# A hybrid decoder layer in fp32: reordered seams between stages, and attention with both heads' scores side by side

## The chip, the cores and the metric

The kernel runs on one core of one Trainium2 chip. The metric is device time of one launch in microseconds, median of several runs. TensorE is called PE below, its weight loads PEld, VectorE DVE, ScalarE ACT, GpSimd POOL, SyncE SP.

## The reference

One step of one layer for a prompt of 512 tokens and a sample group of 8 sequences with one token each, 520 columns in all, model width 1024, fp32:

- `x = x + 1/2 SwiGLU_1(rmsnorm(x))`, hidden width 2816.
- `h = rmsnorm(x)`, `u = h @ w_in`, whose columns are three gates (3 x 1024), z and xBC of an SSD branch (1024 and 1536), 16 dt, three parts of a short convolution (3 x 512), and q, k, v of a stick-breaking attention (3 x 512).
- Branch A, Mamba-2 SSD: 16 heads of 64, state 128, two B/C groups, causal convolution of width 4, chunks of 128 tokens. Within a chunk the decayed products of C and B are applied to x; chunk states are carried on; then `silu(z)` and a grouped norm.
- Branch B: gated convolution of width 3.
- Branch C, 8 heads of 64 with normed q and k: `z = q.k / 8 + bias`; `keep = -softplus(z)` under a strictly causal mask; the weight of key j for query i is `exp(log_sigmoid(z_ij) + sum of keep over the keys between j and i)`; the weights multiply v. The sample tokens attend to 512 cached positions in 4 pages each.
- `m = sum_i sigmoid(gate_i) * (y_i @ w_proj_i)`, `x = x + m @ w_out`, then a second half SwiGLU.

Outputs are both groups' y, the new k and v, the SSD states and the tails of both convolutions.

## The kernel before

Activations lie transposed: 128 model dimensions on the partitions, 520 tokens along the free axis, cut into two halves of 260 for PE. Dense work is done in units. A unit is 128 output columns over up to 8 tiles of 128 of the contraction (one for each k): SP loads its fp32 weights (512 KB) into one of four `stage` slots (`load_unit`); ACT rounds them to the fp32r format (`round_unit`, L418, into `w_hi`); DVE subtracts to get the remainder (`rest_unit`, L423, into `w_lo`); PE multiplies hi by hi, hi by lo and lo by hi (`multiply_unit`, L442), 48 matmuls of 128x260. `w_hi` and `w_lo` have two slots, so a unit is rounded only when the unit two before it is done. Its result lies in two PSUM banks, 0 and 1 or 2 and 3 in turn (`acc`), and DVE evacuates it. Other PSUM work shares banks 4 to 7.

Each engine runs its own program in the order written; semaphores connect them (`wait_ge`, `then_inc`). A `Signal` is a semaphore raised once at the start by SP, so that loops can wait on a turn before the first. There are 36 of these. The stages in order, and what the change touches:

- Start: SP raises the semaphores (L498 to L502) and then loads norms, x and the first weights. ACT and DVE split x and units 0 and 1; PE does units 0 and 1 interleaved by k, with the first statistics (`first_stats`, L1611) ahead of the last k. Unit 2 is rounded in the first turn of `ffn_a` (L669, L953), when unit 0 is done.
- First FFN, then the dt unit.
- Attention loop (L1644 for PE, L708 for ACT, L1018 for DVE): four turns, each for a pair of heads in one 128-row tile (rows 0 to 63 one head, 64 to 127 the other) with 8 dense units between. `scores(e)` multiplies k and q of one head for four key blocks (512, 384, 256 and 128 queries, `SCORE_AT`, `SCORE_W`) into banks 4 to 6. DVE adds the bias (`bias_z`, L1036), ACT makes `log(1+exp(-|z|))` in two parts of 640 (`softplus_log`, L721 to L723), DVE completes the softplus, masks it and splits it into hi and lo (`softplus`, L1044 to L1057). `tails(e)` sums softplus over later keys into the same banks (L1675, L1681); DVE takes this off (`take_tail`, L1062), ACT exponentiates (L734), DVE masks (`mask_weights`), and `values()` multiplies by v for both heads (L1692). PE's order in a turn is: units 0 to 3 with the norms of q and k, `scores(0)`, unit 4, transposes of v (L1709), half of unit 5, `tails(0)`, half of unit 5, `scores(1)`, unit 6, a quarter of unit 7, `tails(1)`, the rest of unit 7, `values()`.
- Gate units, kept in DRAM. Beside eight of them POOL multiplies the cached keys of each sequence by its query (L1498, 128x2048) and DVE reduces the products (L1156). SP loads 16 pages at first and later ones as places come free.
- Preparation of the SSD: transposes of dt, cumulative sums, products of C and B (`score_bc`, L1772, masked by DVE into `cb`, L1239), B transposed (`b_tok`, L1233), values of the cached pages (L1797).
- SSD loop over 8 tiles of x. For tile t: part of the dense units of the short convolution; chunk states (L1840); `turn(t+1)`, the transpose of the next tile (L1815); more of the dense units; outputs (L1855, L1859). ACT makes the decays from broadcast rows of the cumulative sums, `csb`, which POOL loads (L1538) for t+2 when tile t's outputs are done. DVE carries states (`tile_states`, L1278 and L1283), multiplies decays (`head`, L1291 and L1294), and does the sample tokens' states (`state_c`).
- Gating, output projection, second FFN.

## Time and profile before

| | us |
|---|---|
| median of 3 runs | 1480.89 (1479.32 to 1481.51) |
| profiled execution | 1479.76 |
| its span, first to last instruction | 1477.7 |
| PE busy in it | 1425.7 (96%) |
| PEld busy | 1394.6 (94%) |
| DVE busy | 802.8 (54%) |
| ACT busy | 485.8 (33%) |
| POOL busy | 194.6 (13%) |

A profile row gives time and instruction counts of one execution. In a group of waits the name left of the arrow waits, the one to its right ended the wait. In a timeline a row begins with its start in the span and its duration, both in us, and the bracket at its end is the idle time of that engine just before it, with what ended it. A merged row ("x8") holds successive instructions; its duration runs to the end of the last. Matmuls are pipelined, so successive rows overlap. An fp32 matmul is recorded as two instructions. Mean busy shares hide that the stages have different limits: the stage must be read by itself.

### The profile page before, as it was taken

The numbers are of one execution on the slowest core, as the hardware profiler recorded it, in microseconds if no ns is written. First come the engines' busy times: TensorE is split into PE (matmuls) and PEld (weight loads), VectorE is DVE, ScalarE is ACT, GpSimd is POOL, SyncE is SP. The second block draws the span as 40 slices with busy tenths as digits, with TensorE's granted clock in tenths as the row PEclk, the third lists the DMA queues.
The fourth block names the chain that finished last, engine by engine and source line by source line (L and its number), as shares of the span: only waits on it lengthen the run. The fifth ranks groups of instructions, "written<-read, shape, count | busy, mean of one in ns | idle before, by whom it ended". The sixth has DMA issues, their size and how long they took to land.

```text
span 1477.7 us, 28457 instructions
## 1 busy us (share of the span) xinstructions
PE 1425.7 (96%) x11676; PEld 1394.6 (94%) x11676; DVE 802.8 (54%) x983; ACT 485.8 (33%) x651; POOL 194.6 (13%) x187
## 2 busy tenths in 40 slices
PE   5999999999999999999999698999999999999999
PEld 5999999999999999999997688899999999999999
DVE  4444444333346557476787599885556564443222
ACT  5222232222243435342132464453332222322111
POOL 1000000010100000005700011210136750000000
PEclk9999999999999999999999899999999999999999
DMA  5232333333332313328956944556345543323332
GB/s 160 87 99 85 95 90 86 90 113 107 110 108 58 85 43 100 86 66 282 305 175 193 152 138 143 146 173 196 90 128 162 180 142 93 91 86 90 92 92 83
DMA packets 274776, 180.99 MB, mean 122 GB/s; under 512 B 13744, under 2 KB 253584, under 8 KB 274592
## 3 DMA queue, kind: packets, MB, share of 16 engines
q1 hardware_dynamic: 264512, 151.56, 36.1%
q0 software_dynamic: 6752, 22.27, 4.7%
q10 hardware_dynamic: 3456, 6.39, 1.2%
q8 instruction: 38, 0.62, 0.2%
q14 instruction: 18, 0.15, 0.0%
HBM read 162.42 MB, written 17.77 MB: 122 GB/s over the span
## 4 chain that ended last, share of the span: by engine, by line
PE 83%; DVE 10%; ACT 3%; issue 2%; DMA 1%; SPq 0%; DVEq 0%; ACTq 0%; POOL 0%; POOLq 0%
PE ps L442 75%; PE ps L1885 2%; DVE w_lo L423 2%; PE ps L1665 1%; PE ps L1675 1%; DVE gbuf L1294 1%; ACT w_hi L418 1%; PE ps L1681 1%; DVE hin L1283 1%; PE ps L1692 1%; DVE state L1306 1%; DVE ysm L1307 1%; DVE csb L1291 1%; DMA csb<-cs_kept 1%; PE ps L1797 0%
## 5 line engine op out<-in xcount | busy, mean ns | idle before, releaser
L442 PE MATMUL ps<-xg_hi,w_hi 128*128 128x260 f32 x2512 | 516.1, 287 | 22.2 <-DVE w_lo L423 21.7
L442 PE MATMUL ps<-xg_hi,w_lo 128*128 128x260 f32 x2512 | 508.4, 284 | 0.0
L442 PE MATMUL ps<-xg_lo,w_hi 128*128 128x260 f32 x2512 | 507.8, 284 | 0.0
L423 DVE TENSOR_TENSOR w_lo<-stage,w_hi 128x1024 fp32r<-128x1024 f32 (+1 forms) x229 | 302.0, 1319 | 264.1 <-ACT w_hi L418 260.2
L442 PEld LDWEIGHTS ps<-xg_hi,w_hi 128*128 128x128 f32 x2512 | 390.3, 190 | 28.1 <-issue 21.4
L442 PEld LDWEIGHTS ps<-xg_hi,w_lo 128*128 128x128 f32 x2512 | 389.6, 190 | 0.0
L442 PEld LDWEIGHTS ps<-xg_lo,w_hi 128*128 128x128 f32 x2512 | 389.3, 190 | 0.0
L418 ACT ACTIVATE w_hi<-stage 128x1024 fp32r<-128x1024 f32 (+1 forms) x229 | 237.3, 1036 | 330.0 <-PE ps L442 255.9
L442 PE MATMUL ps<-hid_hi,w_hi 128*128 128x260 f32 x704 | 141.9, 283 | 0.0
L442 PE MATMUL ps<-hid_hi,w_lo 128*128 128x260 f32 x704 | 141.5, 282 | 0.0
L442 PE MATMUL ps<-hid_lo,w_hi 128*128 128x260 f32 x704 | 141.3, 282 | 0.0
L442 PEld LDWEIGHTS ps<-hid_lo,w_hi 128*128 128x128 f32 x704 | 108.6, 188 | 0.0
L442 PEld LDWEIGHTS ps<-hid_hi,w_hi 128*128 128x128 f32 x704 | 108.4, 188 | 0.0
L442 PEld LDWEIGHTS ps<-hid_hi,w_lo 128*128 128x128 f32 x704 | 108.3, 188 | 0.0
L677 ACT ACTIVATE hid_hi<-prod 128x520 f32 (+1 forms) x44 | 28.1, 639 | 188.3 <-DVE prod L963 188.3
L675 ACT ACTIVATE silu<-silu 128x520 f32<-128x520 f32 x44 | 28.1, 638 | 170.9 <-DVE silu L944 170.9
L944 DVE TENSOR_TENSOR silu<-ps,rstd 128x520 f32<-128x520 f32 x44 | 30.8, 699 | 87.6 <-PE ps L442 84.7
L963 DVE TENSOR_TENSOR prod<-ps,silu 128x520 f32<-128x520 f32 x44 | 30.8, 700 | 61.9 <-PE ps L442 61.6
L966 DVE TENSOR_TENSOR hid_lo<-prod,hid_hi 128x520 f32 (+1 forms) x44 | 32.6, 742 | 40.6 <-ACT hid_hi L677 40.6
L976 DVE SCALAR_TENSOR_TENSOR x<-ps,x 128x520 f32<-128x520 f32 x24 | 16.8, 700 | 53.7 <-PE ps L442 53.7
L1464 POOL COPY sumsq<-sq 128x520 f32<-128x520 f32 x2 | 1.2, 620 | 318.5 <-ACT sq L647 318.5
L1498 POOL TENSOR_TENSOR pages<-pages,qb 128x2048 f32<-128x2048 f32 x8 | 37.9, 4742 | 20.5 <-DMA pages<-in_cache_sb_k 20.5
(299 smaller groups left out, 1451.0 us busy)
## 6 DMA issues: line engine op xcount, KB each, us to landing
stage<-in_w_in SPq DMA_DIRECT2D x69, 512.0 KB, 5.0
stage<-in_ffn_w_gate SPq DMA_DIRECT2D x44, 512.0 KB, 3.9
stage<-in_ffn_w_up SPq DMA_DIRECT2D x44, 512.0 KB, 3.8
stage<-in_ffn_w_down SPq DMA_DIRECT2D x32, 448.0 KB, 3.7
stage<-in_ffn_w_down SPq DMA_DIRECT2D x16, 512.0 KB, 3.9
pages<-in_cache_sb_k SPq DMA_DIRECT2D x32, 256.0 KB, 4.4
pages<-in_cache_sb_v SPq DMA_DIRECT2D x32, 256.0 KB, 3.6
gates<-gates_kept POOLq DMA_DIRECT2D x24, 260.0 KB, 4.1
```

The lines of the kernel that those rows point to most:

```text
L418: nc.scalar.activation(w_hi[:, r, 0:kt, :], stage[:, s, 0:kt, :], ACT.Copy).then_inc(hi_ready, 1)
L423: nc.vector.tensor_tensor(w_lo[:, r, 0:kt, :], stage[:, s, 0:kt, :], w_hi[:, r, 0:kt, :].bitcast(F32), ALU.subtract).then_inc(unit_split, 1)
L442: mm = nc.tensor.matmul(out[:, h, :], wt[:, r, k, :], v[:, h * HALF:(h + 1) * HALF], start=start and k == 0 and n == 0, stop=stop and k == ...
L675: nc.scalar.activation(silu[:, :], silu[:, :], ACT.Silu).then_inc(silu_ready, 1)
L677: nc.scalar.activation(hid_hi[:, ds(h, 1), :], prod[:, :].unsqueeze(1), ACT.Copy).then_inc(hid_hi_ready, 1)
L944: return nc.vector.tensor_tensor(dst, acc(o), halves(rstd[:, :]), ALU.mult)
L963: nc.vector.tensor_tensor(halves(prod[:, :]), acc(o), halves(silu[:, :]), ALU.mult).then_inc(acc_read, 1)
L966: nc.vector.tensor_tensor(hid_lo[:, ds(h, 1), :], prod[:, :].unsqueeze(1), hid_hi[:, ds(h, 1), :].bitcast(F32), ALU.subtract).then_inc(hid ...
L976: nc.vector.scalar_tensor_tensor(halves(x[:, c, :]), acc(o), factor, halves(x[:, c, :]), ALU.mult, ALU.add).then_inc(acc_read, 1)
L1283: last = nc.vector.scalar_tensor_tensor(hin[:, c + 1, cols], hin[:, c, cols], ch_dec[:, c, 2 * t + e:2 * t + e + 1], ps[:, 5, P * c + HD * ...
L1498: nc.gpsimd.tensor_tensor(tiles, tiles, query.unsqueeze(1).broadcast_to([P, PAGES, SB_T, P]), ALU.mult).then_inc(kq_ready.sem, 1)
L1885: mm = nc.tensor.matmul(acc(o + n)[:, h, :], wt[:, r, 4 * n + k, :], v[:, 8 + 4 * n + k, h * HALF:(h + 1) * HALF], start=k == 0 and m == 0 ...
```

## The change

1. Start: SP's semaphore raises come after the loads of x; PE runs 14 small matmuls on constants before the first unit; unit 2 gets weight buffers of its own (`w2_hi`, `w2_lo`, unit `THIRD`) and PSUM banks 6 and 7, unit 3 banks 4 and 5, and both are rounded one step earlier.
2. Attention: `scores` now takes a step (`part`) instead of a head. Step 0 does key blocks 0 and 1 of both heads, step 1 blocks 3 and 2, the heads alternating from matmul to matmul, each into its own bank. `bias_z` follows the steps. The two softplus parts are 384 and 896 wide instead of 640 and 640. Softplus of head 1 follows that of head 0, `tails(0)` and `tails(1)` stand behind units 5 and 6, and `take_tail(0)` moves behind softplus of head 1, the evacuation of unit 5 and `rest_unit` of unit 7.
3. Cached keys: the POOL multiply is issued as two halves; a table load of ACT comes after the loop of gates instead of before it.
4. SSD: `csb` has three buffers, the first loaded as soon as the sums are stored; `turn(0)`, the value sums and the dense work are in another order around them; `b_tok` and `cb` are copied one step earlier; ACT rounds the second unit before the decays of tile 0. Buffers are laid out anew (`ysq`, `sctail`, `dt_end` move).

```diff
@@ -85,7 +85,7 @@
 SCORES = 1280
-SCORE_PARTS = (slice(640, SCORES), slice(0, 640))
+SCORE_PARTS = (slice(896, SCORES), slice(0, 896))
 CONSTS = 6
...
@@ -187,6 +187,10 @@
         sq_first, _ = plan(ARENA - 4 * T * DT, ("sq_first", [P, DT, T], F32))
+
+        w2_hi, w2_lo, _ = plan(ARENA - 4 * T * DT - 8 * KMAX * P, ("w2_hi", [P, KMAX, P], F32R),
+                               ("w2_lo", [P, KMAX, P], F32R))
+        THIRD = U_FFN1A + 2
         gates, end_gates = plan(after_x, ("gates", [P, GATE_SLOTS, T], F32))
...
@@ -256,7 +262,14 @@
         def acc(o):
-            return ps[:, 2 * (o % 2):2 * (o % 2) + 2, 0:HALF]
+            bank = {O_FFN1A + 2: 6, O_FFN1A + 3: 4}.get(o, 2 * (o % 2))
+            return ps[:, bank:bank + 2, 0:HALF]
+
+        def high(u0):
+            return w2_hi[:, :, :] if u0 == THIRD else w_hi[:, u0 % SPLITS, :, :]
+
+        def low(u0):
+            return w2_lo[:, :, :] if u0 == THIRD else w_lo[:, u0 % SPLITS, :, :]
...
@@ -412,34 +425,37 @@
         def round_unit(u0, step, kt):
-            s, r = u0 % STAGES, u0 % SPLITS
+            s = u0 % STAGES
             nc.scalar.wait_ge(w_landed[s], 16 * (u0 // STAGES + 1) + 16 // STAGES * step)
-            nc.scalar.wait_ge(unit_done, u0 + 1 + step)
-            nc.scalar.activation(w_hi[:, r, 0:kt, :], stage[:, s, 0:kt, :], ACT.Copy).then_inc(hi_ready, 1)
+            if u0 != THIRD:
+                nc.scalar.wait_ge(unit_done, u0 + 1 + step)
+            nc.scalar.activation(high(u0)[:, 0:kt, :], stage[:, s, 0:kt, :], ACT.Copy).then_inc(hi_ready, 1)
...
         def rest_unit(u0, step, kt):
-            s, r = u0 % STAGES, u0 % SPLITS
+            s = u0 % STAGES
             nc.vector.wait_ge(hi_ready, u0 + 1 + step)
-            nc.vector.tensor_tensor(w_lo[:, r, 0:kt, :], stage[:, s, 0:kt, :], w_hi[:, r, 0:kt, :].bitcast(F32),
+            nc.vector.tensor_tensor(low(u0)[:, 0:kt, :], stage[:, s, 0:kt, :], high(u0)[:, 0:kt, :].bitcast(F32),
                                     ALU.subtract).then_inc(unit_split, 1)
...
-            r = u0 % SPLITS
+            hi_w, lo_w = high(u0), low(u0)
             out = acc(o0)
...
             if begin == 0:
-                if start:
+                if o0 == O_FFN1A + 3:
+                    nc.tensor.wait_ge(rms_ready, 1)
+                elif start and o0 != O_FFN1A + 2:
                     nc.tensor.wait_ge(acc_read, o0 + 1 + ostep)
...
                     nc.tensor.wait_ge(*ready(k))
-                for n, (wt, v) in enumerate(((w_hi, hi), (w_hi, lo), (w_lo, hi))):
+                for n, (wt, v) in enumerate(((hi_w, hi), (hi_w, lo), (lo_w, hi))):
                     for h in range(2):
-                        mm = nc.tensor.matmul(out[:, h, :], wt[:, r, k, :], v[:, h * HALF:(h + 1) * HALF],
+                        mm = nc.tensor.matmul(out[:, h, :], wt[:, k, :], v[:, h * HALF:(h + 1) * HALF],
                                               start=start and k == 0 and n == 0,
...
@@ -495,17 +511,17 @@
         def _(sp):
-            for s in signals:
-                sp.sem_inc(s.sem, s.n)
-            sp.sem_inc(kv_written, 32)
-            for kept in gate_kept:
-                sp.sem_inc(kept, 16)
             sp.dma_start(norms[:, :, :], ins["norms"]).then_inc(norms_landed, 16)
...
                     load_unit(1, 0, w["ffn1_w_up"][:, :, 0:P], DT)
+            for s in signals:
+                sp.sem_inc(s.sem, s.n)
+            sp.sem_inc(kv_written, 32)
+            for kept in gate_kept:
+                sp.sem_inc(kept, 16)
...
@@ -665,8 +681,10 @@
                         u, o = u_a + 4 * a + j, o_a + 4 * a + j
-                        if n > 1 or a or j:
+                        if n > 1 or a:
                             round_unit(u + 1, 4 * i, DT)
+                        elif j % 2 == 0:
+                            round_unit(u_a + 3 + j // 2, 0, DT)
                         if a == 0 and j == 0:
...
@@ -693,6 +711,7 @@
                 first_high(k)
+            round_unit(THIRD, 0, DT)
             for k in range(DT):
...
@@ -717,7 +736,7 @@
                     for n, part in enumerate(SCORE_PARTS):
-                        act.wait_ge(z_biased.sem, z_biased.now(t, 2 * e + n))
+                        act.wait_ge(z_biased.sem, z_biased.now(t, (2 + e, e)[n]))
                         link(nc.scalar.activation(lg[:, e, part], zb[:, e, part], ACT.Abs))
...
@@ -748,10 +767,10 @@
                 round_unit(U_ATT + 6, up, DT)
-                weights(0)
-                round_unit(U_ATT + 7, up, DT)
                 softplus_log(1)
                 softplus_high(1)
+                round_unit(U_ATT + 7, up, DT)
+                weights(0)
                 round_unit(U_ATT + 8, up, DT)
...
@@ -791,10 +810,10 @@
             assert G_PRE == 4 and G_PREP == 2
-            act.preload_act_table_set("natural_log_exp_and_others")
             with act.Fori(0, NS // SLOTS) as i:
...
                     pass_gate(G_PRE + b, SLOTS * i)
+            act.preload_act_table_set("natural_log_exp_and_others")
             act.wait_ge(zd_ready, 1)
...
@@ -856,11 +876,13 @@
             act.wait_ge(prep_d, 7)
+            round_unit(U_SSD + 1, 0, DT)
             decays(0, 0)
...
                 it, u = t // 2, U_SSD + 3 * (t // 2)
-                round_unit(u + (1, 3)[t % 2], 0, DT)
+                if t:
+                    round_unit(u + (1, 3)[t % 2], 0, DT)
                 if t < SSD_T - 1:
...
@@ -1030,11 +1055,17 @@
-                def bias_z(e):
-                    dve.wait_ge(scored.sem, scored.now(t, e))
-                    for part in SCORE_PARTS:
-                        nc.vector.tensor_scalar(zb[:, e, part], flat[:, 2048 + part.start:2048 + part.stop],
-                                                sb_bias[:, ds(2 * t + e, 1)], None, ALU.add).then_inc(z_biased.sem, 1)
+                def bias_z(part):
+                    dve.wait_ge(scored.sem, scored.now(t, part))
+                    for e in range(2):
+                        bias = sb_bias[:, ds(2 * t + e, 1)]
+                        if part == 0:
+                            nc.vector.tensor_scalar(zb[:, e, 0:512], ps[:, 4 + e, :], bias, None, ALU.add)
+                            nc.vector.tensor_scalar(zb[:, e, 512:896], ps[:, 6 + e, 0:384], bias, None, ALU.add
+                                                    ).then_inc(z_biased.sem, 1)
+                        else:
+                            nc.vector.tensor_scalar(zb[:, e, 896:SCORES], ps[:, 4 + e, 0:384], bias, None, ALU.add
+                                                    ).then_inc(z_biased.sem, 1)
...
@@ -1080,6 +1111,7 @@
                 rest_unit(U_ATT + 5, up, DT)
+                bias_z(1)
                 softplus(0)
...
@@ -1087,15 +1119,14 @@
                                       ).then_inc(v_tok_ready.sem, 1)
-                take_tail(0)
                 rest_unit(U_ATT + 6, up, DT)
+                softplus(1)
                 wait_unit(dve, U_ATT + 5, up)
...
                        ).then_inc(acc_read, 1)
-                bias_z(1)
+                rest_unit(U_ATT + 7, up, DT)
+                take_tail(0)
                 mask_weights(0)
-                rest_unit(U_ATT + 7, up, DT)
-                softplus(1)
                 wait_unit(dve, U_ATT + 6, up)
...
@@ -1202,6 +1233,14 @@
                     rest_unit(U_GATE + g + 1, SLOTS * i, DT)
+                    if i and b == 3:
+                        for k in range(GROUPS):
+                            dve.wait_ge(cb_made, k + 1)
+                            chunks = "p (c l) -> p c l"
+                            nc.vector.tensor_tensor(cb[:, k, :].rearrange(chunks, c=CH),
+                                                    ps[:, (6, 4)[k], :].rearrange(chunks, c=CH),
+                                                    upto[:, :].unsqueeze(1).broadcast_to([P, CH, P]), ALU.mult
+                                                    ).then_inc(cb_ready, 1)
                     t = ds(SLOTS * i + b, 1)
...
@@ -1495,8 +1527,10 @@
                     query = qb[:, :, ds(SLOTS * i + b, 1), :].rearrange("p t o f -> p (o t) f")
-                    nc.gpsimd.tensor_tensor(tiles, tiles, query.unsqueeze(1).broadcast_to([P, PAGES, SB_T, P]),
-                                            ALU.mult).then_inc(kq_ready.sem, 1)
+                    pair = [P, PAGES // 2, SB_T, P]
+                    for half in (tiles[:, 0:PAGES // 2], tiles[:, PAGES // 2:PAGES]):
+                        last = nc.gpsimd.tensor_tensor(half, half, query.unsqueeze(1).broadcast_to(pair), ALU.mult)
+                    last.then_inc(kq_ready.sem, 1)
...
@@ -1535,15 +1569,16 @@
                     row = cs_kept[2 * t + e:2 * t + e + 1, :].rearrange("o f -> (o f)")
-                    pool.dma_start(csb[:, 2 * (t % 2) + e, :], row.partition_broadcast(P)).then_inc(cs_landed[t % 2], 16)
+                    pool.dma_start(csb[t % 3][:, e, :], row.partition_broadcast(P)).then_inc(cs_landed[t % 3], 16)
             pool.wait_ge(cs_stored, 16)
+            load_cs(0)
             pool.wait_ge(pvd_done.sem, pvd_done.now(NS // SLOTS - 1, SLOTS - 1))
-            load_cs(0)
             load_cs(1)
+            load_cs(2)
             for t in range(SSD_T):
-                if t < SSD_T - 2:
+                if t < SSD_T - 3:
                     pool.wait_ge(y_summed.sem, y_summed.now(0, t))
-                    load_cs(t + 2)
+                    load_cs(t + 3)
                 add_y(t)
...
@@ -1636,6 +1671,8 @@
             pe.wait_ge(consts_set, CONSTS)
+            for _ in range(14):
+                nc.tensor.matmul(ps[:, 7, 0:P], ones[:, :], ones[:, :], start=True, stop=True)
             ffn(1, U_FFN1A, O_FFN1A, U_FFN1B, O_FFN1B)
...
@@ -1656,17 +1693,21 @@
-                def scores(e):
-                    pe.wait_ge(qk_normed.sem, qk_normed.now(t, 1))
+                def scores(part):
+                    if part == 0:
+                        pe.wait_ge(qk_normed.sem, qk_normed.now(t, 1))
+                    else:
+                        pe.wait_ge(z_biased.sem, z_biased.now(t, 1))
+                    for j, bank, at in (((0, 4, 0), (1, 6, 0)), ((3, 4, 0), (2, 4, 128)))[part]:
+                        for e in range(2):
+                            rows = slice(HD * e, HD * e + HD)
+                            mm = nc.tensor.matmul(ps[:, bank + e, at:at + SCORE_W[j]], kh[rows, P * j:P * j + P],
+                                                  qh[rows, P * j:NP], start=True, stop=True)
+                    mm.then_inc(scored.sem, 1)
+
+                def tails(e):
                     if e:
                         pe.wait_ge(tail_taken.sem, tail_taken.now(t, 0))
-                    rows = slice(HD * e, HD * e + HD)
-                    for j in range(CH):
-                        mm = nc.tensor.matmul(flat[:, 2048 + SCORE_AT[j]:2048 + SCORE_AT[j] + SCORE_W[j]],
-                                              kh[rows, P * j:P * j + P], qh[rows, P * j:NP], start=True, stop=True)
-                    mm.then_inc(scored.sem, 1)
-
-                def tails(e):
                     for j in reversed(range(CH)):
...
@@ -1702,20 +1743,19 @@
                 scores(0)
-                unit(4)
+                unit(4, end=4)
+                scores(1)
+                unit(4, begin=4)
                 wait_output(pe, O_ATT + 2, 8 * t)
...
                 mm.then_inc(v_turned.sem, 1)
-                unit(5, end=4)
+                unit(5)
                 tails(0)
-                unit(5, begin=4)
-                scores(1)
                 unit(6)
-                unit(7, end=2)
                 tails(1)
-                unit(7, begin=2)
+                unit(7)
                 values()
...
@@ -1821,10 +1861,10 @@
-            turn(0)
             for t in range(SSD_T):
...
                 if t == 0:
+                    turn(0)
                     pe.wait_ge(b_tok_ready, GROUPS)
...
@@ -1832,6 +1872,7 @@
                     mm.then_inc(v_summed, 1)
+                    dense(4, 8)
                 pe.wait_ge(xd_ready.sem, xd_ready.now(0, t))
```

## Rows read from the trace of the kernel before

**Rows 1.** Waits of PE, whole span: line waited for, total us, times, longest us.
```profile
PE ps L442 <- DVE w_lo L423: 21.7, 10, 11.2
...
PE ps L1855 <- DVE gbuf L1294: 9.6, 7, 2.3
PE ps L1675 <- DVE spl_lo L1055: 1.7, 4, 0.4
```

**Rows 2.** Timeline of the start: start us, us, instruction, idle before.
```profile
3.10 0.39 SPq L503 DMA_DIRECT2D norms<-in_norms  x1
...
32.36 0.48 PE L442 MATMUL ps<-xg_hi,w_hi 128*128 128x260 f32 x2 [4.28 <-DVE w_lo L423]
```

**Rows 3.** Timeline of PE in the first turn of attention.
```profile
434.41 2.42 PE L1665 MATMUL ps<-qh,kh 64*128 64x512 f32 x8
436.76 0.51 PE L442 MATMUL ps<-xg_hi,w_hi 128*128 128x260 f32 x2
...
442.64 0.60 PE L1709 MATMUL ps<-ident,vr 128*128 128x128 f32 x4
...
445.93 0.22 PE L1675 MATMUL ps<-spl_hi,after_r 128*128 128x128 f32 x1
...
448.64 0.46 PE L442 MATMUL ps<-xg_hi,w_hi 128*128 128x260 f32 x2
...
469.37 2.37 PE L1692 MATMUL ps<-zb,v_tok 128*64 128x512 f32 x16
471.68 0.51 PE L442 MATMUL ps<-xg_hi,w_hi 128*128 128x260 f32 x2
```

**Rows 4.** Timeline of DVE in the same turn.
```profile
436.98 1.68 DVE L1036 TENSOR_SCALAR zb<-ps,sb_bias 128x640 f32<-128x640 f32 x2 [1.64 <-PE ps L1665]
438.57 1.22 DVE L423 TENSOR_TENSOR w_lo<-stage,w_hi 128x1024 fp32r<-128x1024 f32 x1
440.31 0.83 DVE L1050 SCALAR_TENSOR_TENSOR spl<-zb,lg 128x640 f32<-128x640 f32 x1 [0.52 <-ACT lg L723]
...
448.84 1.49 DVE L1062 TENSOR_TENSOR zb<-zb,ps 128x1280 f32<-128x1280 f32 x1 [0.39 <-PE ps L1681]
```

**Rows 5.** Timeline of ACT in the same turn.
```profile
439.44 0.83 ACT L723 ACTIVATE lg<-lg,one 128x640 f32<-128x640 f32 x1
...
450.36 1.28 ACT L734 ACTIVATE zb<-zb 128x1280 f32<-128x1280 f32 x1 [4.78 <-DVE zb L1062]
```

**Rows 6.** Timeline of ACT, POOL, DVE and PE in the loop over cached keys.
```profile
683.18 1.28 ACT L794 ACT_TABLE_LOAD   x1 [5.83 <-DVE prod L454]
...
685.15 4.56 POOL L1498 TENSOR_TENSOR pages<-pages,qb 128x2048 f32<-128x2048 f32 x1 [0.46 <-DMA pages<-in_cache_sb_k]
685.57 5.23 DVE L423 TENSOR_TENSOR w_lo<-stage,w_hi 128x1024 fp32r<-128x1024 f32 x1 [2.82 <-ACT w_hi L418]
...
690.85 0.51 PE L442 MATMUL ps<-xg_hi,w_hi 128*128 128x260 f32 x2 [3.15 <-DVE w_lo L423]
```

**Rows 7.** Timeline of ACT, PE and DVE at the seam to the SSD loop.
```profile
819.44 1.28 ACT L819 ACTIVATE gbuf<-csb,cs_tok 128x128 f32<-128x128 f32 x4 [8.72 <-DMA csb<-cs_kept]
...
828.05 2.05 PE L1840 MATMUL ps<-xde,b_tok 128*128 128x128 f32 x8 [10.86 <-DVE yc L1361]
...
830.13 0.29 DVE L1278 COPY hin<-ps 128x128 f32<-128x128 f32 x1 [2.22 <-PE ps L1840]
...
843.03 0.29 DVE L1278 COPY hin<-ps 128x128 f32<-128x128 f32 x1 [1.83 <-PE ps L1840]
```

**Rows 8.** Stretches: us, PE, PEld, DVE, ACT, POOL busy (instructions), granted clock, DMA share, GB/s.
```profile
33.00:36.40 3.40, 3.40 (x18) 3.40 (x17) 2.45 (x3) 1.59 (x2) 0.00 (x0) 0.51 0.52 154
691.90:695.20 3.30, 3.30 (x17) 3.30 (x16) 3.30 (x2) 1.06 (x1) 3.30 (x1) 0.50 0.24 86
841.00:938.00 97.00, 86.33 (x822) 83.49 (x821) 93.29 (x158) 47.77 (x99) 13.69 (x17) 1.00 0.51 144
...
13.00:16.00 3.00, 2.83 (x13) 2.86 (x14) 3.00 (x6) 3.00 (x5) 0.00 (x0) 1.00 1.08 380
```

47 lines of the change are left out of this document (23 added, 24 removed).

## The prediction

> **What bounds the kernel now.** I read the page first: TensorE (PE) is busy 96% of a 1477.7 us span, so only three things can move the end: PE's waits, stretches in which its clock is at the lower of its two levels (1.2 GHz instead of 2.4), and PE's work itself. Then the list of waits, PE's only [rows 1]: waits for the remainder of split weights (w_lo) sum to 21.7 us, 11.2 of it the very start, before the first matmul; then 9.6 us in seven waits of at most 2.3 for VectorE (DVE) in the SSD loop; attention costs only 1.7 us in its four turns. One more, of 10.86, stands ahead of the first chunk states [rows 7]. Then the timelines around each wait, engine by engine, to see what ended it. The change touches four places; each is summed as time saved at the point where PE is dense again.
>
> **The start.** SyncE issues its first load at 3.10 [rows 2]; ahead of it stand 39 semaphore increments (36 signals, one for the k and v writes, two for kept gates), which now come after the x loads. The programs begin at about 1, so the loads and what follows them, up to the first matmul, come about 2.1 us earlier. Unit 2 of the first FFN waits 4.28 us for its split [rows 2]; then come 3.4 us at a granted clock of 0.51, with 18 matmuls started where full clock would start some 28: 1.5 us lost [rows 8]. It now has its own weight buffer and banks, is rounded while units 0 and 1 run, and no wait is left for it. What is late next: its rounding (about 1.06) and remainder (1.22) stand ahead of the squares and their sum, up to 0.5 us of waiting at the first statistics. Unit 3 is split behind unit 1, in the first 3 of unit 2's 5.9 us, and covered. The 14 small matmuls run on an idle PE before the first weights land and should bring the clock up early: before, only 13 matmuls started from 13 to 16, as slow as the 17 or 18 at 0.5, though the row shows a clock of 1.00 there [rows 8]; worth 1.3 in all. 2.1 + 4.3 + 1.5 + 1.3 - 0.2: **9.0 us saved**. Bounds: 6 (landing limits the loads, or the clock is down again at the first unit) and 9.5.
>
> **The cached keys.** A gate unit waits 3.15 us [rows 6] and the lower clock follows, 0.50 for 3.3 us, another 1.5 lost [rows 8]. Its remainder took DVE 5.23 us where the same operation takes 1.22 [rows 4, 6]: it began at 685.57, just after a GpSimd (POOL) multiply (685.15, 4.56 us), and ended 1.1 us after that one. ScalarE (ACT) had rounded the unit late, behind a table load of 1.28. With the table load after the loop the rounding ends at about 684.2 and the remainder goes ahead of that multiply; the halves of the multiply bound any other such wait to 2.3 us. Both edits remove the same stall: **4.5 us saved**. Bounds: 2.5 (the loads behind it, which end several of ACT's waits in this loop, give some back) and 5. The table load itself goes where ACT waits for the reduced scores anyway.
>
> **The seam to the SSD loop.** PE's order before is: the transposes of tile 0, which wait for the masked cb; half a unit; the value sums; then 10.86 us of waiting until 828.05 [rows 7]. The wait is for DVE's copy of these sums, behind a w_lo, behind ACT, which sat 8.72 us on the DMA of csb [rows 7]. Now csb of tile 0 is loaded long before, into a place of its own; ACT rounds the next unit before it touches csb; cb and b_tok are copied earlier. By durations: gates and value products done by 810, half a unit to 813, transposes, sums to 815, half a unit, and the states at 818 instead of 828.05, at full clock in half of their 2.05. DVE takes them from 819.4 instead of 830.13. From there the stage is DVE's, not PE's: 93.29 us busy of 97, PE 86.33 [rows 8]. So the saving is read from DVE. It has 11.1 us of work for tile 0 (830.13 to 843.03 less a wait of 1.83 for PE) [rows 7] and comes to tile 1 at about 830.7: **12 us saved**, kept through the loop. PE itself gains 13 at that point and gives the rest back in waits. That ACT runs further ahead on three csb buffers saves nothing more, as DVE did not wait for it. Bounds: 7 (the row of C, which SyncE loads behind the value sums and beside four csb rows, lands late) and 13.5.
>
> These three give 25.5 us.
>
> **Attention.** One turn, from the first scores to the end of the values, takes 471.68 - 434.41 = 37.27 us. Its pieces: scores of one head 2.35 (twice), a unit 5.88, tails of one head 2.71 (twice), values of both heads 2.31 [rows 3]. The heads' scores use rows 0 to 63 and 64 to 127 of the array. No row shows two row halves at once, so both heads cost between 2.35 (full overlap) and 4.7 (none), and 9.4 if alternating hinders. The nearest row is the values': the two heads use two column halves there, over the same columns as the scores, and 16 matmuls take 2.37 where 8 of scores take 2.42 [rows 3]. I take overlap: 1.7 us for the first step (512 + 384 columns a head), 0.85 for the second, 2.15 less PE work a turn.
>
> The Trainium skill (TensorEngine Tiling, Theoretical Speedup) gives up to 2x for a contraction of 64; by that page the scores' saving would be the same 2.1 or so. No row here shows it yet.
>
> But the order on DVE changes too. Head 1's tails wait until head 0's have left PSUM (tail_taken), and take_tail(0) has moved behind softplus(1), the evacuation of unit 5 and the remainder of unit 7. I follow the chain, t = 0 at the first scores. On DVE n elements cost n/0.96 ns + 0.15 us (640: 0.83, 1280: 1.49, w_lo's 1024: 1.22; so 256: 0.42, 384: 0.55, 520: 0.70, 896: 1.08) [rows 4]; on ACT n/1.2 ns + 0.2 (1280: 1.28), Ln 0.1 more (640: 0.83) [rows 5].
> Scores end 1.7. DVE biases four pieces, 1.9 to 4.3; w_lo of unit 5 to 5.4; second scores end 5.55; bias of two 384s, 5.8 to 6.8. ACT's logs begin at 6.4 (the 384 part is first in line and now comes last) and are ready at 8.1 and 11.0. DVE: max-add and mask of 384 to 9.1, of 896 to 12.6; remainders, with ACT's rounding between, to 14.7; min-subtract to 16.1; evacuation 17.0; v_tok 17.6; w_lo of unit 6 18.8. By then PE has done half a unit, scores, half a unit, transposes (8.9), unit 5 (14.8), tails 0 (17.5) and waits **1.3 us** for that w_lo. Unit 6 runs 18.8 to 24.7. DVE: softplus(1) to 24.7; evacuation 25.6; w_lo of unit 7 26.8; take_tail(0) 28.2. PE waits **3.5 us** for it. This number hangs on DVE alone: 9.4 us of it against unit 6's 5.88. Behind that wait stand the tails, unit 7 and the values: 28.2 + 2.71 + 5.88 + 2.31 = 39.2; DVE and ACT are in time for the values (34.9). So a turn is 39.2 instead of 37.27, **+2.0 us**: 4.8 of new waits against 2.15 of work, 0.4 of an old wait and some seams of interrupted units.
>
> And the clock: idle stretches of 3.15 and 4.28 were each followed by 3.3 us at the lower level, costing 1.5 [rows 2, 6, 8]; those of at most 2.3 in the SSD loop were not (clock 1.00) [rows 1, 8]. A wait of 3.5 belongs with the former: tails 1 and the head of unit 7 at half rate, **+1.5 us**. Together +3.5, four turns: **+14.0 us**. Bounds per turn: -3 (no waits at all) and +10 (alternating hinders).
>
> **Sum.** -25.5 + 14.0 = -11.5 on the span: 1466.2. The profiled execution took 1479.76, 2.1 more than its span, and the median shown is 1.1 above that: 1469.
>
> **Rivals.**
> (B) The clock holds over the 3.5 us waits: 6 us back, 1463. For it: 3.5 is only 0.35 above the shortest wait that cost the clock, and the stretches before it are dense. Against: both waits of this size lost it.
> (C) The attention order works as it reads: DVE has slack that I do not see, no waits, 2.55 less per turn: 1480.9 - 25.5 - 10.2 = 1445. Against: DVE's 9.4 us are sums of measured durations.
> (D) The row halves do not overlap: the steps take 3.2 and 1.5, ACT's logs start 2.1 later, each turn +5.6, together +22.4: 1478.
> (E) Slower: alternating row halves hinders, as each matmul then pays its weight load and fill in full. Both heads' scores take 9.4, 6.85 above my 2.55, all ahead of DVE's chain: +10.3 a turn, +41: 1497. It decides for slower from +6.4 a turn, which is scores of 5.5 us. For it: the old order never alternated; against: alternating column halves cost nothing.
> (F) The SSD seam gives 7 instead of 12, as DVE meets a late row of C: 1474.
>
> **Chances.** My case 0.50 (own range 1465 to 1474), B 0.17, C 0.10, D 0.09, F 0.08, E 0.06. The range leaves out most of C and all of E: 1455 to 1478. This kernel's runs tell 0.2%, 3 us, from no change. Faster than that: my case, B, C, F and a third of D, 0.88; the same 0.05 and slower 0.07, from the rest of D and E.
>
> **What would show it.** Start: the first load near 1.0, no wait at unit 2. Keys: no wait above 1 us, no table load between the gates. Seam: the first chunk states some 8 us after the value products, not 18, and DVE over 95% busy behind them. Attention, each turn: PE waits 3.5 us at head 1's tails for the tail subtraction and 1.3 at unit 6 for w_lo, matmuls at the lower clock follow, and 16 score matmuls of both heads take 2.6 us. A wait under 1 us there, or scores near 4.7, would show attention mis-sized, and a time below 1463 or above 1475 the sum wrong.

## The result, and the profile after

The changed kernel takes 1476.18 us (median of 16 runs; before, in the same comparison, 1480.07). The ratio is 0.9964, 95% interval 0.995 to 0.9978: faster by 3.9 us between the medians and by 5.3 by the ratio (its interval is 3.3 to 7.4 us), where 11.5 was forecast. Its profiled execution took 1477.69 us with a span of 1475.7, and that of before had a span of 1477.7, so the two traces differ by 2.0 us. The account below is made between these two spans, at points where TensorE (PE) is dense again.

| stretch, at its end | before, us | after, us | gained or lost | forecast |
|---|---|---|---|---|
| start, to the dt unit's statistics | 408.62 | 400.84 | -7.8 | -9.0 |
| attention, to the transposed query | 658.61 | 668.02 | +17.2 | +14.0 |
| cached keys, to the transposed dt | 733.75 | 738.92 | -4.2 | -4.5 |
| second value products | 807.05 | 811.40 | -0.8 | in the seam |
| seam, to the states of tile 1 | 841.94 | 842.84 | -3.5 | -12 |
| rest of the SSD loop, to the merge | 948.69 | 946.19 | -3.4 | in the seam |
| merge to the end | 1477.7 | 1475.7 | +0.5 | 0 |

The waits of PE in the changed kernel, whole span (engine and line, what it waited for, total us, times, longest us), against [rows 1]:

```profile
PE ps L1716 <- DVE zb L1093: 13.8, 4, 3.5
PE ps L458 <- DVE w_lo L437: 7.8, 9, 1.5
PE ps L1881 <- DVE yc L1393: 7.7, 1, 7.7
PE ps L1896 <- DVE gbuf L1326: 7.4, 7, 2.3
PE ps L458 <- issue: 2.6, 2, 2.3
```

The 21.7 us of w_lo waits have become 7.8, and the long one at the start is gone. In their place stand four waits of 3.5 for the tail subtraction. The wait ahead of the first chunk states is still there, 7.7 instead of 10.86 [rows 7]. The 2.3 us of `issue` are the wait ahead of unit 1 at the start.

**Attention.** The first turn, PE and then VectorE (DVE), against [rows 3, 4]:

```profile
426.64 1.77 PE L1704 MATMUL ps<-qh,kh 64*128 64x512 f32 x8
...
431.41 0.93 PE L1704 MATMUL ps<-qh,kh 64*128 64x128 f32 x8
...
445.37 0.55 DVE L1081 SCALAR_TENSOR_TENSOR spl<-zb,lg 128x384 f32<-128x384 f32 x1
...
451.62 0.70 DVE L966 TENSOR_TENSOR xb<-ps,rstd 128x520 f32 x1 [0.27 <-PE ps L458]
452.23 1.21 DVE L437 TENSOR_TENSOR w_lo<-stage,w_hi 128x1024 fp32r<-128x1024 f32 x1
453.37 1.48 DVE L1093 TENSOR_TENSOR zb<-zb,ps 128x1280 f32<-128x1280 f32 x1
...
454.98 0.47 PE L1716 MATMUL ps<-spl_hi,after_r 128*128 128x128 f32 x1 [3.44 <-DVE zb L1093]
```

Both heads' scores take 2.7 us where two heads took 4.8. DVE starts head 1's softplus at 445.37 and reaches the tail subtraction, which head 1's tails wait for, only at 453.37: 9.5 us of nearly unbroken DVE work against one unit of PE. In the stretches behind the wait (us, busy time and instructions of PE, PEld, DVE, ACT, POOL, granted clock, DMA share, GB/s) the granted clock is at its lower level, for 6.3 us in turns 1 and 3, and for 3.4 in turns 2 and 4:

```profile
454.90:458.40 3.50, 3.42 (x14) 3.33 (x15) 1.37 (x3) 2.20 (x2) 0.00 (x0) 0.50 0.50 143
458.40:461.40 3.00, 3.00 (x14) 2.90 (x13) 1.01 (x1) 0.00 (x0) 0.00 (x0) 0.52 0.00 0
522.20:525.50 3.30, 3.28 (x14) 3.19 (x15) 1.37 (x3) 2.15 (x2) 0.00 (x0) 0.58 0.54 152
```

The turns take 67.24, 65.96 and 67.23 us where they took 62.3 (the fourth has another end).

**Seam.** What ScalarE's queue (ACTq), SyncE's (SPq), POOL and DVE did there, and below it how long the stores of the gates took to land, over the whole run:

```profile
815.18 0.99 SPq L598 DMA_DIRECT2D state<-in_state_ssd  x2
815.45 2.12 POOL L1572 DMA_DIRECT2D csb<-cs_kept  x4 [54.06 <-PE ps L1837]
...
817.46 0.34 ACTq L475 DMA_DIRECT2D gates_kept<-prod  x1
...
819.97 0.17 DVE L1299 MEMSET hin<- 128x128 f32 x1
...
828.68 0.70 DVE L1303 TENSOR_TENSOR sumsq<-rstd 128x520 f32<-128x520 f32 x1 [8.55 <-issue]
...
DMA to landing us min/median/max: 2.0/4.0/11.1
```

DVE stands for 8.55 us ahead of line 1303. The trace names no releaser ("issue"), but the code does: just above stands a wait for the last gate's store, whose buffer is overwritten later. The store was issued at 817.46 and took 11.1 us, the longest of all, where the median is 4.0; so it landed at 828.56, and DVE went on at 828.68. The copy of the value sums (yc) and so the first chunk states sit behind it on DVE. Before the change the same wait stood at the same place and cost nothing, because the store was already there:

```profile
810.70 0.38 ACTq L459 DMA_DIRECT2D gates_kept<-prod  x1
810.83 0.37 SPq L582 DMA_DIRECT2D state<-in_state_ssd  x1
814.12 0.64 DVE L1272 TENSOR_TENSOR sumsq<-rstd 128x520 f32<-128x520 f32 x1
```

Of the same store, KB and us from issue to landing, before and then after:

```profile
gates_kept<-prod ACTq DMA_DIRECT2D x1, 260.0 KB, 2.7
gates_kept<-prod ACTq DMA_DIRECT2D x1, 260.0 KB, 11.1
```

Before, it was issued 0.13 us ahead of the same burst of loads (two states, four cs rows, 2 MB together) and landed at 813.4, ahead of DVE, which had no idle time there. The changed order lets the value products, which release these loads, end ahead of the last gate, so the store is issued 2.3 us behind the first of them. That this order is what makes it late is a theory at this point.

### The profile page after: what moved, and what is told of

It is laid out like the page before. It is cut to its first block, busy times and chain, and to the rows that moved or that the text cites. A ratio compares the mean times of both kernels' runs of the same rounds, so it can differ in the third digit from the quotient of the medians.

```text
span 1475.7 us, 28521 instructions
## 1 busy us (share of the span) xinstructions
PE 1427.3 (97%) x11704; PEld 1398.1 (95%) x11704; DVE 802.6 (54%) x991; ACT 486.3 (33%) x651; POOL 199.7 (14%) x195
## 4 chain that ended last, share of the span: by engine, by line
PE 79%; DVE 11%; ACT 3%; issue 3%; SPq 2%; DMA 1%; DVEq 0%; ACTq 0%
PE ps L458 72%; DVE w_lo L437 2%; PE ps L1926 2%; DMA stage<-in_w_in 1%; PE ps L1716 1%; PE ps L1704 1%; SPq L556 1%; DVE hin L1314 1%; DVE gbuf L1326 1%; ACT w_hi L432 1%; PE ps L1733 1%; PE ps L1722 1%; DVE ysm L1339 1%; DVE csb L1323 1%; DVE state L1338 1%
## 5 line engine op out<-in xcount | busy, mean ns | idle before, releaser
L458 PEld LDWEIGHTS ps<-hid_hi,w_hi 128*128 128x128 f32 x704 | 108.4, 188 | 0.0
L695 ACT ACTIVATE hid_hi<-prod 128x520 f32 (+1 forms) x44 | 28.2, 640 | 185.2 <-DVE prod L987 185.2
L693 ACT ACTIVATE silu<-silu 128x520 f32<-128x520 f32 x44 | 28.2, 640 | 167.0 <-DVE silu L966 167.0
L1532 POOL TENSOR_TENSOR pages<-pages,qb 128x1024 f32<-128x1024 f32 x16 | 41.2, 2601 | 13.8 <-DMA pages<-in_cache_sb_k 13.7
```

The source lines that it names most:

```text
L458: mm = nc.tensor.matmul(out[:, h, :], wt[:, k, :], v[:, h * HALF:(h + 1) * HALF], start=start and k == 0 and n == 0, stop=stop and k == kt ...
L693: nc.scalar.activation(silu[:, :], silu[:, :], ACT.Silu).then_inc(silu_ready, 1)
L695: nc.scalar.activation(hid_hi[:, ds(h, 1), :], prod[:, :].unsqueeze(1), ACT.Copy).then_inc(hid_hi_ready, 1)
L1532: last = nc.gpsimd.tensor_tensor(half, half, query.unsqueeze(1).broadcast_to(pair), ALU.mult)
```

## The experiments

All are made from the changed kernel, and the time of a single run says nothing of differences of a few us (16 runs of the changed kernel span 1471.4 to 1480.3). Times are medians; line numbers shift by a few between kernels.

**E1, the seams without the attention.** Score steps, DVE order and tails of before; the rest as changed.

```diff
-                def scores(part):   # both heads, two steps
+                def scores(e):      # one head, four matmuls
-                softplus(1) ... take_tail(0)      (unit 7's remainder between)
+                take_tail(0) ... bias_z(1) ... softplus(1)
```

> The changed kernel with the attention of before (scores head by head, softplus head by head, the tails where they were); the seams (start, cached keys, way into the SSD loop) as changed. Theory 1 (read from the two traces): the attention of the change costs 17.2 us over four turns and the seams give 22, so this kernel should end at 1476.2 - 17.2 = 1459.0 us, 0.986 of the time before; its four turns should have the periods of before (62.3, 62.3, 62.3, 50.7 us) again, with the clock high throughout. Rival: the turns are longer for a cause that lies outside the attention code (the clock after the earlier start, the weights' transfers shifted): then the turns stay 3.5 to 5 us longer each and the time stays near 1474 to 1476 us.

Measured: 1460.04 us, ratio 0.9859 (0.9843 to 0.9874); turns of 62.3 us again, no wait over 0.4 us in them. The attention part costs 16 us by the times, 17.2 by the traces, and the seams alone would have given 20. The rival (a cause outside the attention's code) is out.

**E2, head 0's tail taken earlier.** One line of DVE moved.

```diff
+                take_tail(0)
                 softplus(1)
                 ...
                 rest_unit(U_ATT + 7, up, DT)
-                take_tail(0)
```

> The changed kernel with one line moved: DVE takes head 0's tail ahead of head 1's softplus and unit 5's eviction, no longer behind them. Theory 1: the 3.45 us wait of TensorE at head 1's tails, four times, is DVE's order alone, and the clock falls because of that idle stretch. Then the wait falls to under 1 us a turn, the granted clock stays high behind it (2.3 us a turn on average in the changed kernel), and the time falls by 4 x (2.7 + 2.3) = 20 us, to 1456 us; the 1.2 us wait at unit 6 stays or grows by the time of the moved work (at most 1 us). Rival 1: the clock falls for another cause (the half-row matmuls): then only 4 x 2.7 = 11 us is won, 1465 us. Rival 2: the order only moves the wait to the next user of DVE (head 1's softplus is late for its sums): 1472 to 1480 us.

Measured: 1457.19 us, ratio 0.9842 (0.9827 to 0.9857). PE's waits in the four turns are now

```profile
PE ps L458 <- DVE w_lo L437: 7.3, 8, 1.2
```

and nothing else; the turns take 61.5 us, the clock is 1.00 where it was 0.50. That is 19 us by the medians for one line of order, and 20.3 us in the attention's stretch by the traces: the 3.45 us waits and the clock behind them are the attention's loss, and both come from where take_tail(0) stands on DVE. Rival 1 (a clock lost through the half-row matmuls) is out, since those are unchanged.

**E8, the heads not alternating.**

```diff
-                    for j, bank, at in (...)[part]:
-                        for e in range(2):
+                    for e in range(2):
+                        for j, bank, at in (...)[part]:
```

> The changed kernel with the heads no longer alternating in the score matmuls: within each of the two steps, head 0's two matmuls come before head 1's two. Theory 1: matmuls that use different halves of the rows overlap when issued in turn: the scores of a turn then go from 2.6 us (1.7 and 0.93) back to about 4.5 us, and the time rises by 4 x 1.9 = 7.6 us to 1484 us, or by less where the waits of 1.2 and 3.45 us behind them shrink (DVE gets its scores as late as they end, so they should not). Rival: the order of the four makes no difference (the overlap comes from something else, such as the wider moving operand or the bank): 1476 us and 2.6 us a turn.

Measured: a single run of 1474.17 us, and the two steps of E8's first turn are

```profile
427.23 1.78 PE L1704 MATMUL ps<-qh,kh 64*128 64x512 f32 x8
...
432.01 0.93 PE L1704 MATMUL ps<-qh,kh 64*128 64x128 f32 x8
```

as long as in alternation. My theory 1 was wrong: two matmuls of head 0 followed by two of head 1 cost the same as a strict alternation. What is left as the gain is that both heads are issued together at all. Whether the row halves alone do it stays open: each of these matmuls also has a PSUM bank of its own, and no run takes the two apart (E8's rival). The Trainium skill says that different tiles can load weights and multiply in parallel (TensorEngine Tiling (Array Packing), Key Properties); these rows agree, 1.7 us for 2 x 896 columns where one head's 1280 took 2.35 [rows 3], and show that neighbours in the queue need not alternate for it.

**E14, DVE's order at both waits, the seam untouched.**

```diff
                 softplus(0)                 # its min-subtract split off
+                rest_unit(U_ATT + 6, up, DT)
                 scaled(zs ...)              # evacuates unit 4
-                v_tok copy; rest_unit(U_ATT + 6, up, DT); softplus(1)
+                minimum(0); take_tail(0); softplus(1)
                 scaled(xb ...); rest_unit(U_ATT + 7, up, DT)
-                take_tail(0)
+                minimum(1); v_tok copy
```

> The changed kernel with only DVE's order in the attention changed (unit 6's remainder straight behind head 0's softplus, head 0's tail ahead of head 1's softplus, the minima and the turned values later); the SSD seam as the change has it. Theory 1: the attention's turns go from 66.0 and 67.2 us to 60.1 as in the kernel with both edits, 4 x 6.5 = 26 us in all, and the late gate wait gave about nothing there: 1450 to 1451 us. Rival: the gate wait gave its 8 us in the other kernel and the attention only 18: then this one ends at 1458 us.

Measured: 1450.58 us, ratio 0.9807 (0.979 to 0.9824); turns of 60.1 us with 0.7 us left of waits in each. So the new attention is worth 2.2 us a turn against before (62.3), near the 2.15 us of PE work that were forecast for the scores, once DVE's order suits it; what the change had was the price of its order, 26 us against this one.

**E3, the gate wait moved on DVE.** From ahead of the norm's rstd to the place just ahead of the first unit that overwrites the buffer.

```diff
                 nc.vector.memset(hin[:, 0, :], 0.0)
-                gates_stored(dve, GATES - G_POST)
                 ...
+                    if t == 0:
+                        gates_stored(dve, GATES - G_POST)
                     sc_unit(it, 0)
```

> The changed kernel with DVE's wait for the stores of the last gates moved from ahead of the SSD norm's rstd to the place just ahead of the first unit that overwrites their buffer. Theory 1: DVE stood idle 8.55 us at that wait, since the last gate's store landed 11.1 us after issue, and TensorE's 7.66 us wait for the first combined row behind it hangs on it. Then that wait falls to under 1 us, and with the clock that fell behind it (1.6 us) the time falls by 8 to 9 us, to about 1467.5 us. Rival 1: the gate's C row (read back by a transfer in the same burst) or the first C row of another queue lands as late, and is what the path waits for next: the gain is under 2 us, 1474 to 1476 us. Rival 2: the SSD loop is bound by DVE and takes half of it back: 4 us, 1472 us.

Measured: 1474.95 us, ratio 0.996 (0.9949 to 0.9972): 1 us, not 8. The first chunk states do come at 820.94, and the stall moves one tile on. E3's waits of PE and DVE from 806 to 960 us, and SyncE's queue:

```profile
PE ps L1897 <- DVE gbuf L1325: 14.3, 7, 7.6
...
DVE hin L1308 <- DMA out_ssd_p<-hin: 6.0, 1, 6.0
```

```profile
819.30 2.56 SPq L616 DMA_DIRECT2D out_ssd_conv_s<-xb  x1
821.90 5.23 SPq L618 DMA_DIRECT2D out_ssd_conv_s<-sprev  x1
827.18 2.08 SPq L619 DMA_DIRECT2D out_sc_conv_s<-scprev  x1
829.30 5.14 SPq L425 DMA_DIRECT2D stage<-in_w_in  x1
834.48 0.58 SPq L624 DMA_DIRECT2D out_ssd_p<-hin  x1
```

DVE may not overwrite hin before tile 0's final state is written out. That write was ready at about 824 but is issued at 834.48, behind three writes of convolution states and a weight load. None of my three theories named this; the time fits rival 1, but by another transfer. The forecast path itself is borne out: without the gate wait the first chunk states come 11.7 us behind the value products (11 forecast, 19.5 in the changed kernel, 21.0 before), and those of tile 1 12.7 us earlier than before, measured from the same point; the loop then takes 5.2 us more than before. From 824 to 828 us the DMA engines are over 100% busy and move 20 GB/s, and from 828 to 832 46:

```profile
824.00:828.00 4.00, 2.83 (x39) 2.65 (x40) 3.24 (x6) 3.94 (x10) 0.00 (x0) 1.00 1.24 20
828.00:832.00 4.00, 4.00 (x38) 3.83 (x35) 3.97 (x5) 0.69 (x1) 1.07 (x2) 1.00 1.61 46
```

Those are the 178 KB of convolution states, in over 5000 packets under 512 B.

**E7, the burst held back.** State loads (SyncE) and two pairs of cs rows (POOL) wait for the gate store.

```diff
+            gates_stored(sp, GATES - G_POST)
             load_state(0)
...
+            gates_stored(pool, GATES - G_POST)
             load_cs(1)
```

> The changed kernel, with SP's state loads and POOL's second and third pair of cs rows held until the last gate's store has landed. If the burst of large loads delays the store (theory 1 of the pair), it lands within 3 to 4 us of its issue, DVE's wait at the SSD norm's rstd falls from 8.55 us to about 1 to 2 us, and the writes of the convolution states, now issued later, meet the SSD loop instead; the span then is 1470 to 1476 us, depending on that. If the small-packet writes (issued 3.3 us after the store) delay it, they are held too in this kernel, and the store lands as fast: this run alone shows what the store needs by itself, and the run with the writes behind the loop tells the two apart. If neither does, and the store waits for its own queue, it stays at 9 to 11 us.

Measured: one run, 1477.52 us. In E7 the store and what waits for it are

```profile
814.90 0.34 ACTq L475 DMA_DIRECT2D gates_kept<-prod  x1
...
817.08 0.99 SPq L598 DMA_DIRECT2D state<-in_state_ssd  x2
```

so it landed within 2.2 us, and DVE did not wait. E7 holds back the small writes as well as the loads, so it does not tell the two apart by itself. Where the small writes are elsewhere and the loads as changed, the store still takes 8.6 us (E5), 8.1 (E6), 9.1 (E9) and 9.6 (E13), as told further down. Together these show that the loads delay the store; and 2.7 us for a store issued just ahead of the same loads (before the change) says that it is their place ahead of it that does. The total does not profit: the C row is late in turn (DVE 4.4 us), and the hin write as in E3 (5.4 us).

**E5 and E6, the convolution states written behind the SSD loop;** E6 with the late gate wait as well.

```diff
-            sp.dma_start(outs["ssd_conv_p"], ...)   # and the three other writes
             ...
             wait_sctail(sp)
+            sp.dma_start(outs["ssd_conv_p"], ...)   # and the three other writes
```

> The changed kernel with the four writes of the convolution states (178 KB in over 5000 packets under 512 B, during which the DMA engines moved 16 to 25 GB/s at a full busy share) moved from ahead of the SSD loop to behind it; DVE's wait for the gate store stays where it is. Theory 1: these small packets hold back the last gate's store (11.1 us from issue to landing) and with it the first combined rows: then the store lands 3 to 5 us sooner, DVE's 8.55 us wait shrinks to 3 to 5 us, TensorE's 7.66 us wait likewise, and the time falls by 4 to 6 us, to about 1471 us. Rival 1: the 3 MB of state, C-row and cs-row loads issued in the 6 us around the store hold it back: the landing stays at 9 to 11 us and the time falls by under 1 us here (1475.5). Rival 2: the writes do harm wherever they are, and behind the loop they delay the merge's weights by 5 to 10 us: 1480 us.

> Both moves at once: the gate wait late (which alone gave 1.2 us) and the four small-packet writes behind the SSD loop. Theory 1: with the gate wait away, the next thing the path waited for was the write of the first tile's final state (5.98 us of DVE at the second tile's state, then 7.61 us of TensorE at its y), issued on SP behind those writes and a weight load whose issue took 5.14 us; with the writes gone both waits fall to under 1.5 us each, and the time falls by 7.6 us and 1.5 us of clock, to about 1467 us with the gain of the gate wait. Rival 1: the state, C-row and weight loads alone keep the rings full: the wait shrinks by half only, 1471 us. Rival 2: the writes cost the same behind the loop, 1475 us.

Measured: E5 1480.48 us (ratio 1.0005, 0.999 to 1.0019), E6 1473.61 (0.996, 0.9948 to 0.9973). In E5 the store landed after 8.6 us. Eight kernels with the seam as changed showed 8.7 to 12.9 us for it, and PE waits ahead of the first chunk states that follow it, from 3.9 to 9.6; so 8.6 does not show that the small writes hold it: theory 1 of E5 is not supported. In E6 the waits of E3 are gone as expected: from the second value products to the last y it is 112.2 us instead of E3's 117.5. But from there to the merge E6 takes 19.9 us instead of E3's 16.6. E5 wins 2.3 us up to the last y against the changed kernel and takes 18.3 us instead of 16.0 behind it, with PE waits there that the changed kernel does not have (3.5 for a gate part, 2.3 for a w_lo). So behind the loop the writes cost E5 what it had won and E6 3.3 of 5.3 us, which is rival 2 of both. Why E5's median is 4 us above the changed kernel's stays open: its traced run is not (span 1475.1 against 1475.7).

**E4 and E9, both orders; E9 with the four writes spread in the loop.** E4 is E14's order with E3's wait. E9 adds one write after each of tiles 2, 3, 5 and 6.

> The gate wait moved as in the run before, and DVE's order in the attention changed at both waits: unit 6's remainder straight behind head 0's softplus, then unit 4's eviction, head 0's minimum, head 0's tail, head 1's softplus, unit 5's eviction, unit 7's remainder, head 1's minimum, and only then the turned values. Theory 1: both waits of a turn (1.2 and 3.45 us) go and the clock stays high, 4 x (1.2 + 3.4 + 2.3) = 27 us, plus 8.5 us of the seam: about 1441 us, 0.974 of the time before. Rival: the turned values or the minimum of head 1 come late for the weights' product, so that a new wait of 2 to 3 us stands at the end of each turn: 1450 us. If DVE is the bound of the turn in any order, the turns keep 65 us and only the seam is won: 1467 us.

> The kernel with DVE's new order in the attention and the late gate wait (1450.1 us), and the four small-packet writes of the convolution states now one by one inside the SSD loop, at tiles 2, 3, 5 and 6. Theory: ahead of the loop they cost 5 to 9 us through the first tile's state write (DVE 6 us, TensorE 7.6 us), and behind it they cost 3.9 us through the merge's gates; inside the loop, where the weight and state loads leave the DMA engines 40% free, each takes 3 to 4 us of them and is hidden. Then the first y needs no wait over 2.5 us and the merge starts without one: 1450.1 - 6 = about 1444 us. Rival: any place in the loop delays the weight load or the state behind it by the same 5 to 14 us in all, so that the waits only move by a few tiles: 1448 to 1452 us.

Measured: E4 1450.06 us (0.9798, 0.9784 to 0.9811), E9 1448.18 (0.9787, 0.977 to 0.9804). E4 equals E14: the gate wait alone is worth nothing, as in E3 (again 7.7 us at the second y). In E9 the second y no longer waits, but the writes stand ahead of weights in SyncE's queue:

```profile
833.58 0.68 SPq L626 DMA_DIRECT2D out_ssd_conv_p<-xb  x1
834.31 3.93 SPq L425 DMA_DIRECT2D stage<-in_w_in  x2
838.28 6.47 SPq L620 DMA_DIRECT2D out_ssd_p<-hin  x1
```

ScalarE waits 8.5 us for that weight tile, one tile of the loop takes 17.2 us instead of 13.4. The rival was right.

**E13, the same writes from POOL's queue,** after its sums of tiles 1, 2, 4 and 6, with a semaphore of their own.

```diff
+                if t == 1:
+                    pool.dma_start(outs["ssd_conv_p"], ...).then_inc(conv_written, 16)
```

> DVE's new order in the attention, the late gate wait, and the four writes of the convolution states issued by GpSimd on its own queue inside the SSD loop (behind its sums of tiles 1, 2, 4 and 6). Theory 1: what they delayed was the queue they stood in (the state write behind them landed after up to 15.3 us, and DVE waits for it before it overwrites hin); on another queue the weights, states and state writes pass by: no y waits over 2.5 us, TensorE 100% at the higher clock from 800 to 900 us, 1448.2 - 4 = 1444 us. Rival: the small packets take the DMA engines themselves (busy share 1.4 to 2.1 while 13 to 25 GB/s move), whatever queue they come from: then the state write lands late again and the time stays at 1448 to 1451 us; if GpSimd's own descriptors for 5000 packets take it more than a tile's time, its csb rows come late and it is 1452 to 1460 us.

Measured: 1441.23 us, ratio 0.9734 (0.9719 to 0.9748), the best of all. ScalarE waits 2.6 us for weights in the loop, no y waits over 2.3 us, the state writes land within 5.3 us (15.3 in E9), and from the value products to the last y it is 109.95 us, against 125.6 before, 118.8 in the changed kernel and 113.75 in E9. Against E9 the median is 7 us lower; by the traces 3.8 us of it lie ahead of the last y and 3.0 behind the merge, a stretch that varies from 527.3 to 530.7 us between the traces without any edit to it. It differs from E9 in the queue, by a tile in the places, and in one thing more, which the pages of the profile show. E9's queues over the whole run (packets, MB, share of the DMA engines), then E13's:

```profile
q1 hardware_dynamic: 264512, 151.56, 36.5%
q0 software_dynamic: 6752, 22.27, 4.8%
```

```profile
q1 hardware_dynamic: 259328, 151.38, 36.1%
q0 software_dynamic: 6928, 22.45, 5.2%
```

The same 0.18 MB left as 5184 packets from SyncE and leave as 176 from POOL. So two causes remain for the 3.8 us, and no run separates them: the transfers no longer stand behind the writes in one queue, or the writes are no longer thousands of tiny packets. The Trainium skill says that DMAs of all issuing engines end on the same 16 engines and interleave, so that another engine saves only the sequencer's time (DMA: Bandwidth & Descriptors, Issuing engines are not separate DMA queues). E13 is no test of that rule, since with the queue the packets changed too.

**E10, the cs rows two tiles ahead.**

```diff
-            load_cs(1); load_cs(2)      # and t + 3 in the loop
+            load_cs(1)                  # and t + 2
```

> The changed kernel with the cs rows loaded two tiles ahead as before, no longer three. Theory: the 3.4 us that the changed loop gained from tile 1's states to the merge (103.35 against 106.75 us) come from ScalarE no longer waiting for these rows (19.6 us in six waits before, none after), which had made every second y wait 2.2 us instead of 1.0: this kernel should lose 3 to 3.4 us, 1479.4 us, with y waits of 2.2 and the loop at 106.5 us. Rival: the gain comes from the separate buffers and the order in which the units are rounded, and the rows' distance does nothing: 1476 us and a loop of 103.4 us.

Measured: 1477.11 us, ratio 0.9981 (0.997 to 0.9992). The loop from tile 1's states takes 108.4 us; with three pairs it was 103.35 to 104.6 in the eight traces with the seam as changed, so loading three tiles ahead is worth about 4 us. ScalarE waits 20.5 us for these rows again, and two of the y waits are back at 2.2. The total hides it: with one pair of rows less in the burst the gate store landed after 7.6 us and PE waited 3.0, which gives back most.

**E11, no warm-up matmuls.**

```diff
-            for _ in range(14):
-                nc.tensor.matmul(ps[:, 7, 0:P], ones[:, :], ones[:, :], start=True, stop=True)
```

> The changed kernel without the 14 small matmuls at the start. Theory 1 (as forecast): they bring the clock up before the first unit, so without them unit 0 and part of unit 1 run at the lower level and 1.3 to 2 us are lost: 1477.8 us, and the statistics come 1.3 to 2 us later than at 22.0 us. Rival: the second weight tile, which lands only in time for a start at 11.62 us, sets unit 1 in both cases; unit 0 has 2.25 us of slack behind it, so that a slower unit 0 is hidden and only what is slow behind 11.62 counts: 0 to 0.7 us if the clock comes up during unit 0 or early in unit 1, 1476.5 us.

Measured: 1479.59 us, ratio 0.9996 (0.9981 to 1.0011). The statistics come 1.3 us later, at 23.34. E11's stretch and then the changed kernel's:

```profile
12.00:15.00 3.00, 3.00 (x16) 3.00 (x16) 3.00 (x6) 2.62 (x5) 0.00 (x0) 1.00 1.10 335
```

```profile
12.00:15.00 3.00, 3.00 (x27) 3.00 (x27) 3.00 (x6) 3.00 (x5) 0.00 (x0) 1.00 1.12 332
```

16 matmuls against 27 in 3 us: the lower rate, though the column says 1.00 in both. Its median is 3.4 us above the changed kernel's. I put what exceeds 1.3 down to scatter of the seam, as its traced run has the gate store landing after 12.4 us; that part is not shown.

**E12 and E15, the two edits at the cached keys apart.** E12: the POOL multiply whole, the table load moved. E15: the table load back ahead of the gates, the multiply in halves.

> The changed kernel with the GpSimd multiply of the cached keys in one piece, as before. Theory 1: the table load behind the gates took the 3.15 us wait away by itself (the split of the multiply covers nothing more), so the stretch from the transposed query (668.0) to the transposed dt (738.9) stays at 70.9 us, give or take 0.3. Rival: the halves do the work, since a remainder of DVE behind a whole multiply takes up to 5.2 us: then a wait of 1 to 3 us for w_lo is back in the key loop, with the lower clock behind it where it is long, and the stretch is 72 to 75 us.

> The changed kernel with ScalarE's table load back ahead of the gate units of the cached keys, the multiply still in halves. Theory 1: both edits are needed; the load makes ScalarE 1.28 us late with one unit, whose remainder on DVE then meets a GpSimd half: a wait of 1 to 2 us for w_lo is back, the stretch from the transposed query to the transposed dt goes from 70.9 to 72 to 73.5 us (73.4 with the multiply whole), and the time is 1477.5 to 1479 us. Rival: the halves alone are enough, as DVE loses at most 2.3 us to one, which the split ahead of need covers: the stretch stays at 70.9 us and the time at 1476 us.

Measured: E12 a single run of 1476.17 us, E15 1475.64 (0.9971, 0.996 to 0.9982). The stretch from the transposed query to the transposed dt is 70.90 us in the changed kernel, 73.36 in E12, 70.93 in E15, 75.14 before. The same remainder on DVE, in E12 and then in the changed kernel:

```profile
694.04 5.52 DVE L437 TENSOR_TENSOR w_lo<-stage,w_hi 128x1024 fp32r<-128x1024 f32 x1 [1.74 <-ACT w_hi L432]
```

```profile
693.90 3.06 DVE L437 TENSOR_TENSOR w_lo<-stage,w_hi 128x1024 fp32r<-128x1024 f32 x1 [1.74 <-ACT w_hi L432]
```

Against a whole multiply it takes 5.52 us, and PE waits 2.4; against halves 3.06, and PE waits at most 0.7 in that stretch. Over all traces the longest such remainder is 5.2 and 5.5 us in the two kernels with the whole multiply and 3.0 to 3.4 in the fifteen with halves. So the halves bound the remainder. They do not always save the time: E2, which has both edits, waited 2.0 us for a w_lo there, lost the clock behind it, and took 73.5 us for the stretch, as long as E12; the other fourteen with halves took 70.3 to 71.6. The table load's move added nothing measurable. The Trainium skill says that GpSimd shares its SBUF interfaces with VectorE and contends where an instruction has two SBUF inputs (GPSIMD Engine Reference, Specifications); w_lo has two, and the trace agrees: in E12 it ended 1.1 us after POOL's multiply (693.91, 4.57 us) did.

## Why the prediction was wrong

The time of 1476.18 lies outside my case's own 1465 to 1474 and above the 1475 that I had named as the sign of a wrong sum; the gain is a third of the forecast one.

**Start: -9.0 forecast, -7.8 found.** The first load comes at 0.81 instead of 3.10 [rows 2], the wait of 4.28 at unit 2 is gone, and the warm-ups are worth the 1.3 forecast (E11). Missed: the second weight tile landed late, so PE idled 2.25 us before unit 1, and the first statistics waited 0.9 for the squares where I had put 0.2.

**Cached keys: -4.5 forecast, -4.2 found.** The size holds in this trace, and partly by luck: E2, with the same code there, took 2.6 us more. Of the two edits I said that they remove the same stall; E12 and E15 point to the halves alone.

**Seam: -12 forecast, -7.7 found (0.8, 3.5 and 3.4).** The failed step is "the states at 818 instead of 828.05" and with it "DVE takes them from 819.4". I followed PE, ScalarE and the csb rows, and not DVE's own queue, in which a wait for a store stands ahead of the copy that PE needs, and put it at nothing. Before, it cost nothing, because the store was issued ahead of the burst of loads and landed in 2.7 us. The edit put the store behind 2 MB of loads: it landed after 11.1 us, DVE stood 8.55 us and PE 7.7. With that wait out of the way the states come when I had them, 11.7 us behind the value products (E3), but "kept through the loop" then fails: the write of the first final state is late, the second y waits 7.6 us, and the time gains only 1 us. Rival F had the size (7) and the wrong cause: DVE did not meet a late row of C but a late gate store; in E7, where the store is early, the row of C is late in turn, by 4.4 us. A third step failed the other way: "that ACT runs further ahead on three csb buffers saves nothing more". Before, ScalarE waited 19.6 us in six waits for these rows, and two of the later y waits were 2.2 us where the changed kernel has 1.1; the third buffer took that away, 3.4 us in the change and about 4 by E10. With the store's wait moved and the small writes on POOL the whole stretch gives 15.7 (E13), so 12 was not too high for the place, but for this edit.

**Attention: +14.0 forecast, +17.2 found.** The mechanism stood: waits of 1.2 and 3.45 us where 1.3 and 3.5 were forecast, the scores of both heads in 2.7 us for 2.55. Mis-sized was the clock: "+1.5" a turn. Take the forecast 2.0 of waits and work off the turns' 4.9 and 3.7, and 3.0 is left in turns 1 and 3 and 1.65 in 2 and 4, 2.3 on average. The rows of before that I took it from held only cases of 3.3 us at the lower level; here two of four lasted 6.3.

Some sums of the prediction do not come out, with no weight in the result: 28.2 + 2.71 + 5.88 + 2.31 is 39.1 and not 39.2, PE's own gain at the first chunk states is 11 by its figures (828.05 + 2.05 less 818 and half of 2.05) and not 13, and twice the speed on scores of 4.7 us would save 2.35 and not 2.1.

All misses point the same way: 1.2, 4.3 and 3.2 us, 0.3 for the keys and 0.5 behind the merge. They make up the 9.5 us between -11.5 and the -2.0 of the two spans; by the medians the change is -3.9. Why some turns keep the lower level twice as long stays open: in the changed kernel it was the first and third, in E3 the second and fourth (turns of 65.9, 67.0 and 65.9), in E7 the third alone, with the same instructions and the same wait.

## What to carry to other kernels

When an edit changes the order of transfers, list every wait on every engine behind them, the waits for stores and for output writes too: one that costs nothing has no idle time in the profile, and becomes a stall when its store is issued behind a burst of loads instead of ahead of it. A loss that hangs on the order of one engine's queue can be larger than the work saved (26 us against 9 here), and most of it went with one instruction moved (E2). Writes of tiny packets ahead of loads that are needed cost this kernel several us wherever SyncE issued them; issued by POOL, as few packets, they left no y wait over 2.3 us (E13).

## What the runs showed of the hardware

- Score matmuls of two heads, on different row halves and in PSUM banks of their own, overlap as well in blocks of two as in strict alternation: 1.7 us for 2 x 896 columns in both (E8, one run).
- The same 178 KB of output writes left SyncE's queue as 5184 packets, 34 bytes each on average, and POOL's as 176 (E9, E13).
- 178 KB in packets under 512 B keep the DMA engines over 100% busy for 8 us and more at 20 to 46 GB/s, and a load behind them in the same queue took 5.1 us only to be issued (E3; the second of these stretches holds that load's bytes too).
- A store of 260 KB lands within 2.2 us with the loads held back (E7), in 2.7 issued 0.13 us ahead of 2 MB of loads (before), and in 8.7 to 12.9 issued 1.0 to 3.3 us behind the first of them (eight kernels); PE's wait follows it, from 3.9 to 9.6 us.
- At the start of the program the granted clock reads 1.00 while matmuls start at the lower rate (16 against 27 in 3 us, E11; likewise the last row of [rows 8]). There the count of instructions tells, not the column.
- The lower level behind an idle stretch of 3.45 us lasted 3.4 or 6.3 us, mostly in alternation, with the same instructions.
- A DVE subtraction with two SBUF inputs (128x1024, 1.22 us alone) took up to 5.2 and 5.5 us beside a POOL multiply of 128x2048, and 3.0 to 3.4 at most beside the same multiply in halves (two and fifteen traces).
